# Twelve or eight spare products after two norms, ahead of the gate spread and inside the dilated attention

### What does this kernel compute?

```python
for layer in range(2):                                     # 256 tokens, width 1024, float32
    x = x + 0.5 * swiglu(rmsnorm(x, norm_ffn1), ...)
    x = x + hybrid_mixer(rmsnorm(x, norm_mix), ...)        # HGRN2, gated delta rule, RG-LRU
    x = x + 0.5 * swiglu(rmsnorm(x, norm_ffn2), ...)
x = rmsnorm(x, norm_final)                                 # ("x" norm of the change)
# second block
u = rmsnorm(x, g_pre_mix); proj = u @ w_in                 # retention, dilated attention, two gates
ya = retention(rq, rk, rv) ...; yb = dilated_attention(aq, ak, av) ...
x = x + rmsnorm(mixed @ w_o, g_post_mix)
f = square(relu(rmsnorm(x, g_pre_mlp) @ w_up)) @ w_down
x = x + rmsnorm(f, g_post_mlp)                             # ("acc" norm of the change)
gate = sigmoid(rmsnorm(x, g_pre_ple) @ w_ple_gate + b)
x = x + rmsnorm(gate * (p @ w_ple_in), g_post_ple)

# in the gated delta rule: g = -exp(a_log) * softplus(a + dt_bias); cum = cumsum(g); decay = exp(cum_t - cum_s)
# in the dilated attention: s = q k^T / 8 + mask; pr = exp(s - max); o = (pr @ v) / sum(pr)
```

### Which lines change?

A new function issues n products of a 128 x 128 tile of ones with itself into the colb bank that the next panel will use, after the wait that shows the bank to be free. Nothing reads the result, and the next user of the bank starts it afresh. It is called with 12 ahead of the waits of `spread` (once a layer), with 12 after the sum of a norm of x or acc that isn't followed by the panel of kind "P" (two norms: the final norm of the first block and the norm after the second block's MLP), and with 8 after the first five score units of the dilated attention. The steps carry the number of the next bank.

```diff
         def norm_sum(src, next_="x_update", **more):
             count["norm"] += 1
-            step("norm_sum", n=count["norm"], src=src, x=count["x"], group=count["group"], next=next_, fill=count["fill"], **more)
+            step("norm_sum", n=count["norm"], src=src, x=count["x"], group=count["group"], next=next_, fill=count["fill"], c=n_col, **more)
...
-            step("spread", l=l)
+            step("spread", l=l, c=n_col)
...
-            step("dil", evac=e)
+            step("dil", evac=e, c=n_col)
...
+            def keep_warm(c, n):
+
+                col_bank_free(pe, c - 3)
+                for i in range(n):
+                    mm(colb[:, c % 3, 0:P], ones, ones)
+
             def norm_sum(r):
                 if r["next"] == "fill" and r["n"] > 1:
                     return
...
                 last.then_inc(sem("norm_summed"), 1)
+                if r["src"] in ("x", "acc") and r["n"] > 1 and panels[r["panel"]]["kind"] != "P":
+                    keep_warm(r["c"], 12)
...
             def spread(r):
 
                 l = r["l"]
+                keep_warm(r["c"], 12)
                 pe.wait_ge(sem("gates_ready"), l + 1)
                 pe.wait_ge(sem("rg_gates_read"), l + 1)
...
                 for i in range(5):
                     scores(i)
+                keep_warm(r["c"], 8)
                 for p in range(DIL_S // 2):
                     turn(2 * p)
```

### What did one profiled run look like?

One profiled execution on the slowest core, in us unless ns is written; L12 is line 12 of the kernel. 1 busy time (PEld: TensorE's weight loads), 2 busy tenths in 40 slices (PEclk: granted clock), 3 DMA queues, 4 the chain that ended last, 5 costly groups with the idle time before them and its releaser, 6 DMA issues.

```text
span 1852.9 us, 34220 instructions
## 1 busy us (share of the span) xinstructions
PE 1778.4 (96%) x15136; PEld 1709.9 (92%) x15136; DVE 1070.9 (58%) x1233; ACT 926.1 (50%) x1016; POOL 178.5 (10%) x120
## 2 busy tenths in 40 slices
PE   8999999999999999999999998999999989999986
PEld 7999998899999999998899998989988789999986
DVE  5544778574446544687674445553555556655545
ACT  5433685563335333586563335443435454544444
POOL 0000072000000000063000001591000000000000
PEclk9999998999999999998999999999999999999998
DMA  7555552255554555562146554564255415455540
GB/s 247 179 190 186 157 162 70 71 176 183 186 184 154 188 183 183 170 182 69 70 138 203 183 183 157 165 209 168 92 182 182 137 66 165 157 171 184 186 143 23
DMA packets 206531, 290.99 MB, mean 157 GB/s; under 512 B 4560, under 2 KB 170576, under 8 KB 206128
## 3 DMA queue, kind: packets, MB, share of 16 engines
q1 hardware_dynamic: 205936, 287.04, 47.7%
q0 software_dynamic: 448, 1.77, 0.3%
HBM read 287.75 MB, written 1.05 MB: 156 GB/s over the span
## 4 chain that ended last, share of the span: by engine, by line
PE 78%; DVE 9%; ACT 6%; POOL 4%; issue 3%; DMA 0%; SPq 0%; DVEq 0%; ACTq 0%
PE colb L813 49%; PE acc L813 26%; POOL arena L683 3%; DVE w_lo L1659 2%; ACT w_hi L1264 2%; PE aux L813 2%; DVE u L1744 2%; POOL arena L684 1%; DVE u_lo L1749 1%; ACT op_hi L1369 1%; DVE arena L1859 1%; DMA raw<-ffn_gate 0%; DVE x L1771 0%; DVE x L1759 0%; PE colb L1200 0%
## 5 line engine op out<-in xcount | busy, mean ns | idle before, releaser
L1659 DVE TENSOR_TENSOR w_lo<-raw,w_hi 128x2048 fp32r<-128x2048 f32 x271 | 625.4, 2308 | 517.3 <-ACT w_hi L1264 516.8
L1264 ACT ACTIVATE w_hi<-raw 128x2048 fp32r<-128x2048 f32 x271 | 516.4, 1905 | 389.5 <-PE acc L813 217.4
L813 PE MATMUL colb<-u_hi,w_hi 128*128 128x256 f32 x2256 | 303.2, 287 | 5.6 <-issue 2.4
L813 PEld LDWEIGHTS colb<-u_hi,w_hi 128*128 128x128 f32 x2256 | 284.9, 194 | 11.3 <-issue 5.9
L813 PE MATMUL colb<-u_lo,w_hi 128*128 128x256 f32 x2256 | 295.0, 284 | 0.0
L813 PE MATMUL colb<-u_hi,w_lo 128*128 128x256 f32 x2256 | 294.0, 283 | 0.8 <-DVE w_lo L1659 0.8
L813 PEld LDWEIGHTS colb<-u_lo,w_hi 128*128 128x128 f32 x2256 | 282.2, 193 | 0.0
L813 PEld LDWEIGHTS colb<-u_hi,w_lo 128*128 128x128 f32 x2256 | 280.8, 192 | 1.2 <-DVE w_lo L1659 1.2
L813 PE MATMUL acc<-op_hi,w_hi 128*128 128x256 f32 x1312 | 196.8, 284 | 2.3 <-issue 1.4
L813 PE MATMUL acc<-op_hi,w_lo 128*128 128x256 f32 x1312 | 196.1, 284 | 0.9
L813 PE MATMUL acc<-op_lo,w_hi 128*128 128x256 f32 x1312 | 195.0, 283 | 0.0
(11 more groups left out here) (312 smaller groups left out, 1719.1 us busy)
## 6 DMA issues: line engine op xcount, KB each, us to landing
raw<-w_in SPq DMA_DIRECT2D x78, 1024.0 KB, 5.2
raw<-ffn_gate SPq DMA_DIRECT2D x44, 1024.0 KB, 5.4
raw<-ffn_up SPq DMA_DIRECT2D x44, 1024.0 KB, 5.4
raw<-ffn_down SPq DMA_DIRECT2D x44, 1024.0 KB, 4.9
raw<-w_up SPq DMA_DIRECT2D x16, 1024.0 KB, 5.4
raw<-w_down SPq DMA_DIRECT2D x16, 1024.0 KB, 5.0
raw<-w_out SPq DMA_DIRECT2D x8, 1024.0 KB, 4.9
raw<-w_ret_out SPq DMA_DIRECT2D x8, 1024.0 KB, 4.9
```

What stands on the lines that cost most here:

```text
L813: return pe.matmul(o, a, b, start=start, stop=stop, skip_group_check=True)
L1264: act.activation(split_view(w_hi, r), raw[:, p % RAW_SLOTS, 0:r["kt"] * r["nc"]], ACT.Copy)\
L1659: tt(split_view(w_lo, r), raw[:, p % RAW_SLOTS, 0:r["kt"] * r["nc"]], split_view(w_hi, r).bitcast(F32), ALU.subtract).then_inc(sem("w_lo_r ...
```

### How long did it take before?

| what | before |
|---|---|
| median of 3 runs | 1851.42 us |
| profiled execution | 1854.81 us, span 1852.9 us |
| mean granted TensorE clock | 0.982 of full speed |
| TensorE busy | 1778.4 us (96%) |
| VectorE busy | 1070.9 us (58%) |
| ScalarE busy | 926.1 us (50%) |
| TensorE, share of the chain that ended last | 78% |

### What did the forecast say?

TensorE, busy 96% of the span, was taken to bound the kernel. Gains of 4 us at the spreads, 0.5 us at each of two norms and 1 us in the dilated attention sum to 6 us: 1845 us, range 1837 to 1852 us.

### What happened to the run time?

The kernel needs nearly the same time, 0.33% less.

| | before | after |
|---|---|---|
| median of 20 runs | 1851.66 us (1846.56 to 1857.88) | 1847.30 us (1842.77 to 1848.37) |
| ratio of the times | | 0.9967, 95% interval 0.9958 to 0.9977 |
| profiled execution, span | 1854.81 us, 1852.9 us | 1843.23 us, 1841.4 us |
| mean granted TensorE clock of the profiled execution | 0.982 | 0.992 |

The kernel is faster: by 4.4 us in the medians, and by 6.1 us as the ratio has it (0.0033 x 1851.66 us, interval 4.3 to 7.8 us).

What follows compares the result with a forecast made beforehand.

Steps and rivals of the forecast that it cites:

- The clock was to fall during the spread instead of before it: At each layer's spread: TensorE's clock falls during the spread rather than in the wait, gaining 2 us a layer, 4 us in all.
- The twelve products were taken for 1.4 us: In the 3.04 us wait ahead of the first spread: twelve products add about 1.4 us; about 1.6 us stays empty.
- VectorE was to cap the gain: Behind each spread: VectorE idles only 2.78 us before the scores and must take over the gain; about 4 us can pass.
- The dilated attention was put at 1 us: In the stretch from 1475 us, where the clock stands at 0.50: eight products may spare it, for 1 us.
- The two norms were put at 0.5 us each: After the MLP norm twelve products hold the clock for only a part, counted 0.5 us; the final norm gives 0.5 us likewise.
- the way to the other side: Behind the spread: the clock's fall is put off into denser work and costs more, for 1862 us; slower had chance 0.06.

### Why was the prediction right, and where it was not?

The forecast was 1845 us, 6 us faster, most likely within 0.5% of the time before. The time is 1847.3 us, a ratio of 0.9967 (0.9958 to 0.9977), which is 6.1 us (4.3 to 7.8 us). The outcome holds. That the sum came within 0.1 us of it is luck: several of its terms were mis-sized, and the intervals are wider than most of them.

**The main cause is TensorE's clock at the two spreads.** The spread is the step in which TensorE, after a wait of 3.04 us, copies eight rows of gates to all 128 partitions. With only the spare products ahead of the spreads the kernel took 0.9974 (0.9963 to 0.9985) of the time before, 4.8 us, the larger part of the change. From the start of a spread to the start of the mixer's scores behind it, the path needs 15.16 us without these products and 12.84 us with them, means of two layers in two traces each, which is 2.3 us a layer. When the spare products read 8 rows instead of 128, and so filled the same wait, the ratio was 0.9991 (0.9979 to 1.0004): it isn't the filled wait that pays. In that trace one of the two stretches was short all the same (12.88 us, the other 14.57 us), because the clock fell late there, for a reason that the trace does not show; counted in, the gain is 1.8 us a layer.

**The clock was to fall during the spread instead of before it, for 2 us a layer.** That step held: from 280 to 282 us, at the first spread, the clock was 0.50 before the change and 0.97 with it, and from 282 to 284 us it was 0.50 with TensorE busy throughout. The reason given, that products of 8 rows do not hold the clock, was shown when zeros were added to the gates so that the spread's products read 128 rows: with the same 0.35 us of wait ahead of it, the spread ran at 1.00 and took 3.72 us instead of 5.50 us. The Trainium skill, "TensorE: Matmul & The Clock Gate", section "What's actually happening", says that the gate is set "based on how busy the PE has been recently". The trace does not agree if busy means occupied by any product: with spare products of 8 rows TensorE's idle time before the first spread was 0.14 us, and the spread still took 7.19 us. The same section of the Trainium skill says that the number of products at a kernel's start that run before the clock rises shifts between runs. The traces show the like for the fall: the spread took 4.14 to 5.50 us behind the same twelve products.

**The twelve products were taken for 1.4 us, leaving 1.6 us of the wait empty.** This term was wrong by half. A product in float32 is two records of the profile here (twelve products are 24 records), so the 32 records of 128 columns in 3.73 us from which it was worked out are sixteen products, not thirty-two. Twelve take 2.84 us, and 0.35 us of the wait is left. The sum did not suffer, because the clock's fall in the spread comes from the spread's own rows.

**VectorE was to cap the gain at about 4 us a layer.** The row named for it shows 2.78 us of VectorE's idle time, and no sum leads from there to 4. A cap exists, and it is lower. With the clock at 1.00 through the whole spread TensorE waited 1.52 us for ScalarE, behind VectorE. From the start of the first spread to a sweep of the mixer some 55 us on, the path was then 3.05 us shorter than before, and 2.98 us with the change. The kernel took 0.9972 (0.9961 to 0.9983), no less than with the change.

**The dilated attention was put at 1 us.** The mechanism was right, the size is open. Its chain is 2.6 us shorter in the three traces with the eight full-height products, whose first 49 value records (products of the exponentiated scores with v) take 2.35 us instead of 4.02 us. Timed alone these products gave 0.9992 (0.9982 to 1.0003), between nothing and 3.3 us.

**The two norms were put at 0.5 us each.** Behind the norm of the second block's MLP the chain was 1.1 to 1.2 us shorter in both traces with 128-row products: the sweep with the low weights took 2.89 and 2.74 us there, and 3.62 us in all four traces without them. Behind the final norm of the first block it was 0.1 us shorter in one and 1.2 us longer in the other, where the sweep after the wait took 3.55 us instead of 2.33 us. That has the shape of the way to the other side that the prediction named, a fall that is put off into denser work, but it came in one trace of two, and the 1862 us that the prediction gave for it were worked out from no row. After both norms a second wait (2.31 and 3.04 us) follows one short group of products, and the clock falls all the same. The norms were not timed alone.

### What carries over to other kernels?

Spare products paid here where a single wait stands between two dense stretches of TensorE and the path behind it runs through TensorE; count records per product before sizing them, since float32 took two here. Look at what stands behind the wait too: products on 8 partitions let the clock go down while TensorE was busy throughout, and behind the norms a second wait outlasted one batch of spare products. When the clock is in play, compare several executions, because one trace can differ from the next by more than the change is worth.

### What did the runs show of the hardware that was not expected?

Products that read 8 partitions occupy TensorE and yet the granted clock drops to 0.50 while they run: the spread's sixteen records, behind 2.84 us of full-height products, took 5.50 us, and 3.72 us when they read 128 partitions. Nor is the low clock fixed where nothing was changed: the first sweep with low weights behind the norm after w_o took 2.08 us in the trace of the change and 3.13 to 3.62 us in those of the five other kernels, though the change puts no products there. A sweep of the mixer (`acc<-op_hi,w_hi`) took 3.61 us in one layer of the trace with the spreads' products alone and 3.65 us in one layer of that with the dilated attention's alone, and 2.16 to 2.18 us in the other ten layers. Behind the same wait of 3.68 us after the MLP norm, without spare products, the next four records took 1.20 us in two traces and 0.71 us in a third. Why the last norm's sums took 3.72 us in both traces with 128-row products behind the MLP norm, and 5.26 to 5.37 us in the other four, stays open.
